# Prompt attention from the last query row to the first, with the causal mask added to the bias rows by GpSimd

**Profile.** How to read it: one execution, slowest core, us unless ns; L and a number is a source line. 1 busy time by engine, 2 the same in 40 slices (tenths; PEclk the granted TensorE clock), 3 DMA queues, 4 the chain that set the end, 5 groups by cost and what they waited for, 6 DMA issues and landing times. The chain is left out here.

```text
span 1966.5 us, 22870 instructions
## 1 busy us (share of the span) xinstructions
PE 1865.8 (95%) x8449; PEld 974.8 (50%) x8449; DVE 604.0 (31%) x1418; ACT 296.4 (15%) x514; POOL 191.8 (10%) x278
## 2 busy tenths in 40 slices
PE   8999989899999988998999998999999999996996
PEld 4454445566666655665555444544444444442442
DVE  4201124342424244553232224411111111110687
ACT  2000001122223222333110012300000000000000
POOL 2000004100000002433000000100000000000231
PEclk9999999899999998998999998999999999998998
DMA  7111110532121127999411144689999999997242
GB/s 272 16 37 53 46 43 1 194 142 70 45 70 52 67 81 261 373 380 373 177 68 55 68 183 158 254 349 430 417 419 418 430 416 422 419 426 274 90 130 94
DMA packets 109456, 406.77 MB, mean 207 GB/s; under 512 B 19017, under 2 KB 36490, under 8 KB 97058
## 3 DMA queue, kind: packets, MB, share of 16 engines
q1 hardware_dynamic: 84546, 327.33, 43.0%
q0 software_dynamic: 16496, 56.15, 7.8%
q10 hardware_dynamic: 8304, 21.84, 2.8%
HBM read 354.48 MB, written 50.79 MB: 206 GB/s over the span
## 5 line engine op out<-in xcount | busy, mean ns | idle before, releaser
L2104 PE MATMUL psum<-arena 128*64 128x512 f32 (+1 forms) x1024 | 341.1, 595 | 1.4 <-DVE arena L2198 1.4
L850 PE MATMUL psum<-arena 128*128 128x363 f32 (+1 forms) x768 | 254.9, 477 | 5.0 <-ACT arena L881 4.9
L2104 PEld LDWEIGHTS psum<-arena 128*64 128x64 f32 (+1 forms) x1024 | 129.0, 163 | 179.1 <-issue 177.3
L850 PEld LDWEIGHTS psum<-arena 128*128 128x128 f32 x768 | 140.4, 192 | 78.9 <-ACT arena L881 7.4
L2143 PE MATMUL psum<-arena 128*64 128x512 f32 (+1 forms) x512 | 170.0, 595 | 1.0 <-DVE arena L2212 1.0
L298 PE MATMUL psum<-arena 128*128 128x512 f32 x384 | 166.8, 593 | 0.0
L2143 PEld LDWEIGHTS psum<-arena 128*64 128x64 f32 (+1 forms) x512 | 66.1, 163 | 101.9 <-issue 101.9
L298 PEld LDWEIGHTS psum<-arena 128*128 128x128 f32 x384 | 72.1, 190 | 87.2 <-issue 87.2
L2450 PE MATMUL psum<-arena 128*128 128x512 f32 x256 | 113.7, 602 | 1.4 <-DVE arena L2487 1.4
L1565 PE MATMUL psum<-arena 128*128 128x512 f32 x256 | 113.0, 596 | 1.6 <-PEq L1400 1.6
L2198 DVE TENSOR_TENSOR arena<-psum,g_moe_rows 128x1024 f32<-128x1024 f32 x24 | 29.4, 1224 | 250.4 <-PE psum L2098 250.4
(11 more groups left out here) (289 smaller groups left out, 1894.9 us busy)
## 6 DMA issues: line engine op xcount, KB each, us to landing
arena<-in_w_exp_gate SPq DMA_DIRECT2D x32, 2048.0 KB, 13.5
arena<-in_w_exp_up SPq DMA_DIRECT2D x32, 2048.0 KB, 14.2
arena<-in_w_exp_down SPq DMA_DIRECT2D x32, 2048.0 KB, 10.5
arena<-in_cache_k SPq DMA_DIRECT2D x128, 256.0 KB, 6.9
arena<-in_cache_v POOLq DMA_DIRECT2D x128, 256.0 KB, 7.5
moe_out<-arena ACTq DMA_DIRECT2D x24, 512.0 KB, 11.9
arena<-in_w_in SPq DMA_DIRECT2D x5, 2048.0 KB, 20.1
moe_out<-arena SPq DMA_DIRECT2D x1, 10240.0 KB, 34.7
```

Of the source, the lines that this page charges most:

```text
L850: done = mm(c.bank[7][:, 0:b - a], WG[blk % 2][:, k, q * P:(q + 1) * P], HT[:, k, a:b], start=(k == 0), stop=(k == KD - 1))
L2104: last = mm(out[rows_, :], XT[:, u % 2, k, rows_], c.ring_tile(LOAD[kind, u, r])[:, k, :], start=(k == 0), stop=(k == KD - 1))
```

**Starting point.**

| what | before |
|---|---|
| median of 3 runs | 1969.28 us (1968.94 to 1970.7) |
| time of the profiled execution | 1968.17 us |
| its span in the trace | 1966.5 us |
| granted TensorE clock, mean | 0.975 |
| TensorE busy | 1865.8 us, 95% of the span |
| VectorE busy, ScalarE busy, GpSimd busy | 604.0, 296.4, 191.8 us |
| the touched stage | 367.3 to 735.6 us |
| TensorE busy between 400 and 725 us | 324.4 us |
| TensorE idle for ScalarE's gate copy (L881), 360 to 722 us | 4.9 us in 6 waits, the longest 3.8 |
| the last block (row 7): scores start, gate copy after its exponentials ends | 712.30, 719.15 us |

**Computes.**

```python
s = jnp.einsum('bqhd,bkhd->bhqk', qi, k).astype(jnp.float32) * scale
s = s + ci[..., :, None] - c[:, :, None, :]
s = jnp.where(pi[:, None] >= key_pos[None, :], s, -jnp.inf)
p = jax.nn.softmax(s, axis=-1)
return jnp.einsum('bhqk,bkhd->bqhd', p.astype(v.dtype), v)
```

**Change tried.** Within each head pair the rows are taken from 7 down to 0. The two products of identity and mask go from each block. Before VectorE reads the bias rows of block `m`, GpSimd adds the mask to the 128 diagonal columns of both heads in place, once VectorE has finished block `m - 1`. The mask becomes f32, and the bf16 copies of mask and identity go. All uses of `m % NP` become `row(m)`.

```diff
+    masked = c.sem("row_masked")
+    def row(m):
+        return NP - 1 - m % NP
+
     def parts(m):
-        i = m % NP
+        i = row(m)
         if i < 4:
-            return [(0, 2 * (i % 2), 0, i + 1, True)]
-        return [(0, 0, 0, 4, False), (1, 2, 4, i + 1, True)]
+            return [(0, 2 * (i % 2), 0, i + 1)]
+        return [(0, 0, 0, 4), (1, 2, 4, i + 1)]
 
     def parts_before(m):
-        return 12 * (m // NP) + min(m % NP, 4) + 2 * max(m % NP - 4, 0)
+        return 12 * (m // NP) + 2 * min(m % NP, 4) + max(m % NP - 4, 0)
...
         def _(pool):
...
+            for m in range(N):
+                pr, i = m // NP, row(m)
+                if m % NP == 0:
+                    pool.wait_ge(bh_in[pr % 2], 32 * (pr // 2 + 1))
+                else:
+                    pool.wait_ge(ttr, 2 * parts_before(m))
+                cells = BH[:, pr % 2, :, i * P:(i + 1) * P]
+                nc.gpsimd.tensor_tensor(cells, cells, c.future[:].unsqueeze(1).to_broadcast([P, 2, P]), ALU.add
+                                        ).then_inc(masked, 1)
...
             def scores(m):
...
-                        done = mm(c.bank[bank + hl][:, 0:(b - a) * P], QT[r, i, pr, :], KT[r, a:b, pr, :],
-                                  start=True, stop=not last, skip_group_check=True)
-                        if not last:
-                            done.then_inc(s_mm, 1)
-                    if last:
-                        for hl in range(2):
-                            mm(c.bank[bank + hl][:, (i - a) * P:(i - a + 1) * P], c.ident_b[:], c.future_b[:],
-                               start=False, stop=True, skip_group_check=True).then_inc(s_mm, 1)
+                        mm(c.bank[bank + hl][:, 0:(b - a) * P], QT[r, i, pr, :], KT[r, a:b, pr, :],
+                           start=True, stop=True, skip_group_check=True).then_inc(s_mm, 1)
...
             def bias(m):
-                pr, i = m // NP, m % NP
-                if i == 0:
-                    dve.wait_ge(bh_in[pr % 2], 32 * (pr // 2 + 1))
+                pr, i = m // NP, row(m)
+                dve.wait_ge(masked, m + 1)
```

More of the change, by code:

```diff
@@ L96, in start @@
     c.ident = sb("ident", [P, P])
-    c.ident_b = sb("ident_b", [P, P], BF16)
-    c.future_b = sb("future_b", [P, P], BF16)
+    c.future = sb("future", [P, P])
     c.before = sb("before", [P, P])
@@ L251, in _ @@
             pool.wait_ge(row_pad, 3)
-            g.tensor_scalar(c.future_b[:], c.before[:], BIG, None, ALU.mult).then_inc(const_step, 1)
+            g.tensor_scalar(c.future[:], c.before[:], BIG, None, ALU.mult).then_inc(const_step, 1)
             pool.wait_ge(ident_done, 1)
-            g.tensor_copy(c.ident_b[:], c.ident[:]).then_inc(const_step, 1)
             for t in range(NT):
@@ L796, in scores @@
             def scores(m):
-                pr, i = m // NP, m % NP
-                for q, (half, bank, a, b, last) in enumerate(parts(m)):
+                pr, i = m // NP, row(m)
+                for q, (half, bank, a, b) in enumerate(parts(m)):
                     users = BANK_USER[bank]
@@ L804, in scores @@
                             pe.wait_ge(ttr, 2 * users[at - 1] + hl + 1)
-                        done = mm(c.bank[bank + hl][:, 0:(b - a) * P], QT[r, i, pr, :], KT[r, a:b, pr, :],
-                                  start=True, stop=not last, skip_group_check=True)
-                        if not last:
-                            done.then_inc(s_mm, 1)
-                    if last:
-                        for hl in range(2):
-                            mm(c.bank[bank + hl][:, (i - a) * P:(i - a + 1) * P], c.ident_b[:], c.future_b[:],
-                               start=False, stop=True, skip_group_check=True).then_inc(s_mm, 1)
+                        mm(c.bank[bank + hl][:, 0:(b - a) * P], QT[r, i, pr, :], KT[r, a:b, pr, :],
+                           start=True, stop=True, skip_group_check=True).then_inc(s_mm, 1)
             def turn(m, half):
                 n = parts_before(m) + half
-                k0, k1 = 4 * half, min(4 * half + 4, m % NP + 1)
+                k0, k1 = 4 * half, min(4 * half + 4, row(m) + 1)
                 for hl, (tr, ev) in enumerate(((tr_a, ev_a), (tr_b, ev_b))):
@@ L864, in _ @@
                     gate_half(3 * m + 1)
-                if 1 <= m <= N and (m - 1) % NP >= 4:
+                if 1 <= m <= N and row(m - 1) >= 4:
                     turn(m - 1, 1)
@@ L883, in exp @@
             def exp(m, hl):
-                w = (m % NP + 1) * P
+                w = (row(m) + 1) * P
                 act.wait_ge(low_done, m + 1)
@@ L911, in _ @@
                     keep_gate(3 * m // 2)
-                if m >= 1 and (m - 1) % NP >= 4:
+                if m >= 1 and row(m - 1) >= 4:
                     keep(m - 1, 1)
@@ L930, in bias @@
                     dve.wait_ge(exps, 2 * (m - 1))
-                for q, (half, bank, a, b, _) in enumerate(parts(m)):
+                for q, (half, bank, a, b) in enumerate(parts(m)):
                     for hl in range(2):
@@ L964, in keep_out @@
                 dve.wait_ge(pv, m + 1)
-                v.tensor_copy(AT[:, m % NP, m // NP, :], c.bank[6][:, 0:P]).then_inc(at_ev, 1)
+                v.tensor_copy(AT[:, row(m), m // NP, :], c.bank[6][:, 0:P]).then_inc(at_ev, 1)
             for m in range(N + 2):
```

**Effect.** About level: a run takes 0.3% more time than it did.

The changed kernel takes 1976.56 us (median of 17 executions, 1971.94 to 1983.51), the one before 1970.85 us in the same comparison (17 executions, 1963.04 to 1976.91). The ratio is 1.003 with a 95% interval of 1.0019 to 1.004: slower by 3.7 to 7.9 us.

A forecast was written before the change was run, and what follows sets the result against it. Between 367 and 735 us TensorE is almost never idle, so its work before its last gate product sets the time. The terms -3.8 + 3.8 + 3 + 4.7 give near +7.5 us: forecast 1976.5 us, range 1970 to 1981.

The forecast's parts named there:

- The saving: Mask products on TensorE, between 367 and 735 us: dropping 32 pairs at 0.12 us each saves 3.8 us.
- The start: Stage's first block, now row 7: TensorE resumes about 5.5 us later, less 1.7 us of scores: +3.8, perhaps 1 more.
- Row 6 in the reversed order: Odd slot beside row 0: the gate product waits some 0.8 us for its exponentials, four times: +3 us.
- The tail: Stage's end: 4.7 us of TensorE's work on rows 6 and 7 moves ahead of the last gate product: +4.7 us.
- GpSimd's later masks: Mask adds after the first block's: they run while VectorE waits for exponentials and cost nothing.
- The rival that the prediction named: Start and row 6 cost 1 us together, key loads partly hidden: about 1965.5 us; faster was given 0.12.

**Why the prediction was right.**

The prediction was 1976.5 us, from terms of -3.8, +3.8, +3 and +4.7 us (7.7, written as near 7.5) on a median of 1969.28; the measured median is 1976.56, and the stage grew by 8.0 in the traces. That the two times agree to 0.1 us is luck: the kernel before had a median of 1970.85 in the comparison, so the change cost 5.7 us (3.7 to 7.9), less than was forecast. The mechanisms are what was right. The main cause of the slowdown is the order of the rows: with the rows reversed and the mask left on TensorE the stage took 376.73 us, against 376.22 with the whole change and 368.24 before. Two ends of the stage hold nearly all of it: with the first and the last head pair back in ascending order it took 367.10. Two of the four terms were mis-sized by 1.3 and 1.15 us, with effects that cancel, and a third came out through errors that cancel within it, so the sum came out better than its parts.

- The saving, predicted 32 x 0.12 = 3.8 us, is too large. The step took the distance from a mask pair's start to the next product's as its cost. With the products put back in the reversed order, the eight rows of a head pair took 89.27 us instead of 88.73, which with the change in one wait gives about 0.08 us a mask pair, 2.5 us in all. The gate piece behind a mask pair takes about 0.05 us less to its successor (2.59 against 2.64 us in the timelines), so part of the 0.12 was never lost. The Trainium skill, TensorE: Matmul & The Clock Gate, section Back-to-back issue gap, gives about 81 ns for each product in a stream with weight loads at 128 columns, and 56 ns for an isolated one. Two of the latter make 0.11 us, an estimate from that page with which the trace's spacing of 0.12 us agrees; the measured net cost of the two products is about 0.08 us.

- The start, predicted +3.8 us and perhaps 1 more for the clock, came out by luck. The prediction let TensorE resume about 5.5 us later and took off 1.7 us for scores done in the wait. The parts that it lists (0.8 us for GpSimd's add, four reduces of 0.69 us for two of 0.29, two exponentials of 1.15 us for two of 0.40) make only 4.5 us, and that is what happened: from the arrival of the bias rows to the resumption 6.46 us instead of 1.95, and from the stage's opening, as the rows came 0.3 us earlier, 15.56 instead of 11.32, or +4.2. About 1.5 us of additional scores were done within that wait, which leaves 2.7, not 3.8. The trace shows 1.5 us more at a lower clock after the wait (first gate piece 5.21 us against 4.10, the next scores 2.22 against 1.77), but no run shows that the order brings it: with the first pair alone back in ascending order TensorE resumed after 11.57 us, and the same piece took 5.21 us too. Over all traces it took 4.25 to 5.21 us with row 7 first and 2.71 to 5.21 with row 0 first.

- Row 6 in the reversed order leaves TensorE too little other work while its exponentials are made, since the block weighed beside it is row 0; this was predicted at +3 us and counted against nothing. The waits are there (1.11, 0.62, 0.61 and 0.62 us, 3.0 together), but the ascending order had waits of its own at ScalarE's gate copy, five behind the first one with 1.1 us in all, which went. The net is +1.85 us.

- The tail, predicted +4.7 us because the transposes and weighing of the last rows move ahead of the last gate product, measured +4.4. Behind the last gate product TensorE was busy 5.68 us before and 1.25 us after, in a stretch of 10.58 and 10.59 us. What holds that stretch is SyncE, which issues eight key loads in it: with four of them moved ahead, the stretch fell to 6.04 us. In the kernel before the last rows' work was free, hidden under these loads; the reversed order put it in front of the product that the loads wait for. The same move in the kernel before gained only 3.4 us at the end, since the last weighing and VectorE's copy of it then end last (734.54 us, the next stage at 734.87).

- Measured terms: 4.2 for the resumption, -1.5 for scores done early, +1.5 for the low clock after the wait, 1.85, 4.4 and -2.5, together 8.0. The stage grew by 7.98. Without the clock's term, which differs between executions, 6.5 are left, near the 5.7 us between the medians.

- GpSimd's later masks were predicted to run while VectorE waits for exponentials and to cost nothing. The time says so, but not all of them run in such a wait. Three lines of the changed kernel's groups in the stage, and below them the third one's counterpart in the kernel before:

```profile
L942 DVE CUSTOM_DVE_ANT_0 arena<-psum,arena 128x512 f32<-128x512 f32 x48 | 31.2, 688 | 0.0
...
L801 POOL TENSOR_TENSOR arena<-arena,future 128x256 f32<-128x256 f32 x32 | 23.1, 726 | 325.1 <-DVE arena L942 316.5 <-DMA arena<-cum_forget 8.6
...
L956 DVE TENSOR_SCALAR arena<-arena 128x256 f32<-128x256 f32 x8 | 3.9, 490 | 0.3
```

```profile
L951 DVE TENSOR_SCALAR arena<-arena 128x256 f32<-128x256 f32 x8 | 2.8, 353 | 0.3
```

VectorE's reduces of 512 columns took 688 ns before as well. A mask takes 0.73 us, starts when the reduces of a block are done and is ready long before the next block's: VectorE waited 10.3 us for GpSimd in all, and 10.27 of it is the first block's, mostly the transfer of the bias rows. The Trainium skill, SBUF — State Buffer, section Terms, says that VectorE and GpSimd share a port pair of which one of them holds an exclusive lock. The trace agrees where the two meet. At the end of a head pair GpSimd adds two masks one behind the other (450.74 us, 1.41 us for both), as the next pair's first mask needs no further wait, and VectorE's first divide of row 1 (TENSOR_SCALAR, 451.58) falls into them: it took 0.72 us instead of 0.35, at each of the three changes of pair. That is the mean of 490 ns instead of 353; with the masks left on TensorE it was 353 in the reversed order too. This costs VectorE 1.1 us in all, and TensorE does not wait for it: all its waits in the changed kernel's stage are the one at the start, the four at row 6 and 0.48 us at the end. No reduce is longer for the adds.

The rival that the prediction named, a start and a row 6 that cost 1 us together with key loads partly hidden (about 1965.5 us), fell with the resumption at 15.56 us, 4.2 later, and the unchanged 10.59 us of the tail.

**What to carry to other kernels.**

When an order is reversed, look at both ends. The first item sets how long the pipeline takes to fill, and the last one sets what is left to hide under whatever another engine does after the final product; here the smallest block was best placed first and the largest last. Price an operation that you remove by the period of the loop with and without it, not by the gap that stands beside it in the timeline. And count the waits that the old order has before you add those of the new one.

**What the runs showed of the hardware that was not expected.**

The granted clock in the first 10 to 17 us of the stage differs from execution to execution, with the same work: row 7's first scores took 1.99 us in the changed kernel and 3.79 us with the same order and the mask left on TensorE, where TensorE ran at the lower of its two levels (1.2 GHz). That kernel's first stretch had a granted clock of 0.73:

```profile
369.94:384.85 14.91, 9.91 (x27) 4.84 (x27) 4.02 (x17) 3.97 (x6) 0.48 (x1) 0.73 0.94 328
```

While TensorE waits for the bias rows it costs nothing to be slow, so its slow scores only filled the wait (5.00 us idle instead of 8.49). The piece after the wait does count, and took from 2.71 to 5.21 us in the eight traces. This alone moves the stage by up to 2.5 us between executions, as much as the mask products are worth, so a difference of that size between two traced stages says nothing until these pieces have been compared.
